# Layer norms of an encoder layer: variance by token as columns, reciprocal root spread by a diagonal matmul

**Trace summary.** How to read it: one execution, slowest core, us unless ns; L and a number is a source line. 1 busy time by engine, 2 the same in 40 slices (tenths; PEclk the granted TensorE clock), 3 DMA queues, 4 the chain that set the end, 5 groups by cost and what they waited for, 6 DMA issues and landing times. The chain is left out here.

```text
span 3805.1 us, 65895 instructions
## 1 busy us (share of the span) xinstructions
PE 3526.8 (93%) x27384; PEld 3004.2 (79%) x27384; DVE 1883.9 (50%) x2785; ACT 1013.5 (27%) x1600; POOL 170.3 (4%) x326
## 2 busy tenths in 40 slices
PE   8999999999799993789999899799979999999997
PEld 7888888887677882779997688688858888888885
DVE  5444544444655304767776343313264445445446
ACT  2111111110433214456665621223141111111102
POOL 0000000000000000432221000000000000000000
PEclk9999999999899996889999999899989999999998
DMA  3100100010235422033333231001011001000101
GB/s 118 49 33 33 48 34 33 33 39 1 95 106 138 134 76 95 1 106 96 91 97 121 100 133 39 28 28 34 28 38 40 33 33 50 33 33 33 50 6 56
DMA packets 86120, 225.67 MB, mean 59 GB/s; under 512 B 6576, under 2 KB 55344, under 8 KB 79664
## 3 DMA queue, kind: packets, MB, share of 16 engines
q1 hardware_dynamic: 80944, 210.91, 16.8%
q10 hardware_dynamic: 4992, 12.06, 0.8%
HBM read 176.07 MB, written 46.87 MB: 59 GB/s over the span
## 5 line engine op out<-in xcount | busy, mean ns | idle before, releaser
L289 DVE TENSOR_TENSOR main_acc<-main_acc,ffn_psum 128x512 f32<-128x512 f32 (+1 forms) x1056 | 617.7, 598 | 853.4 <-PE ffn_psum L205 852.8
L194 PE MATMUL ffn_psum<-x_xh,ffn_wi_h 128*128 128x512 f32 (+1 forms) x2112 | 525.5, 357 | 30.2 <-DVE ffn_wi_l L278 18.2
L194 PE MATMUL ffn_psum<-x_xl,ffn_wi_h 128*128 128x512 f32 (+1 forms) x2112 | 525.2, 357 | 0.0
L194 PE MATMUL ffn_psum<-x_xh,ffn_wi_l 128*128 128x512 f32 (+1 forms) x2112 | 525.1, 357 | 0.0
L194 PEld LDWEIGHTS ffn_psum<-x_xh,ffn_wi_h 128*128 128x128 f32 x2112 | 372.8, 188 | 98.1 <-DVE ffn_wi_l L278 18.6
L194 PEld LDWEIGHTS ffn_psum<-x_xl,ffn_wi_h 128*128 128x128 f32 x2112 | 349.6, 188 | 61.2
L194 PEld LDWEIGHTS ffn_psum<-x_xh,ffn_wi_l 128*128 128x128 f32 x2112 | 349.9, 188 | 60.6
L205 PE MATMUL ffn_psum<-ffn_hid_h,ffn_wo_h 128*128 128x512 f32 (+1 forms) x1056 | 380.4, 360 | 12.5 <-DVE ffn_hid_l L297 10.0
L205 PE MATMUL ffn_psum<-ffn_hid_h,ffn_wo_l 128*128 128x512 f32 (+1 forms) x1056 | 377.7, 358 | 0.0
L205 PE MATMUL ffn_psum<-ffn_hid_l,ffn_wo_h 128*128 128x512 f32 (+1 forms) x1056 | 376.7, 357 | 0.0
L249 ACT CAST ffn_hid_h<-ffn_hid 128x1280 fp32r<-128x1280 f32 x44 | 55.6, 1265 | 1065.7 <-DVE ffn_hid L295 1065.7
(11 more groups left out here) (297 smaller groups left out, 5307.0 us busy)
## 6 DMA issues: line engine op xcount, KB each, us to landing
ffn_w_raw_in<-ffn_w_in_dram SPq DMA_DIRECT2D x44, 1024.0 KB, 5.2
rws_pack<-pack SPq DMA_DIRECT2D x160, 225.0 KB, 3.2
ffn_w_raw_out<-ffn_w_out_dram SPq DMA_DIRECT2D x44, 512.0 KB, 3.6
mixin_w_raw<-mix_w_in_dram SPq DMA_DIRECT2D x27, 512.0 KB, 3.6
pack<-mixin_pack SPq DMA_DIRECT2D x4, 2580.0 KB, 15.8
fin_raw<-ca_w_kv_dram SPq DMA_DIRECT2D x16, 512.0 KB, 3.6
pack<-mixin_pack SPq DMA_DIRECT2D x4, 1920.0 KB, 12.5
proj<-mixin_low ACTq DMA_DIRECT2D x12, 640.0 KB, 3.0
```

The costliest lines, as they stand in the source:

```text
L194: mm = nc.tensor.matmul(ps[:, at + c * BANK:at + c * BANK + tn], w[:, slot, cols], x[:, k, t0:t0 + tn], start=(k == 0 and j == 0), stop=(k ...
L289: nc.vector.tensor_tensor(acc[:, o, t0:t0 + tn], acc[:, o, t0:t0 + tn], ps[:, at:at + tn], ALU.add).then_inc(added, 1)
```

**Starting point.**

| what | value |
|---|---|
| median of three runs | 3808.95 us (3808.92 to 3813.78) |
| profiled execution, its span | 3806.89 us, 3805.1 us |
| busy over the span: PE, DVE, ACT | 93%, 50%, 27% |
| granted TensorE clock, mean | 0.967 |
| centre L497, in all four norms | 20 instructions, 2281 ns median |
| variance matmul L487 in the last norm | 80 records, 425 ns mean |
| root L544 in the last norm | 5 instructions, 466 ns mean |

**Computes.**

```python
def _layer_norm(x, g, b, eps=LN_EPS):
    mu = jnp.mean(xf, axis=-1, keepdims=True)
    var = jnp.mean(jnp.square(xf - mu), axis=-1, keepdims=True)
    return ((xf - mu) * lax.rsqrt(var + eps) * g + b).astype(x.dtype)

def layer(x, mem, l):
    x = _layer_norm(alpha * x + 0.5 * _swiglu(x, ...), ...)
    x = _layer_norm(alpha * x + _token_mix(x, ...), ...)
    x = _layer_norm(alpha * x + _memory_attn(x, mem, ...), ...)
    x = _layer_norm(alpha * x + 0.5 * _swiglu(x, ...), ...)
```

**Change tried.** The variance matmul takes the squares as weights and one column of the 1/1024 matrix, so that 128 tokens land on 128 partitions: two columns for a step. Root and reciprocal work on these two columns. ScalarE multiplies an identity by each column, and TensorE spreads the two diagonals over all partitions with the same 1/1024 matrix (the factor 1024 is taken up in the root). VectorE multiplies by the spread result in PSUM. ScalarE does five affines, VectorE three, and the low part of the step before now stands ahead of the multiplication.

```diff
         def var_ps(s):
-            return ps[:, (2 + s % 2) * BANK:(2 + s % 2) * BANK + NT]
+            return ps[:, (2 + s % 2) * BANK:(2 + s % 2) * BANK + 2]
...
+            def variance(s):
                 pe.wait_ge(squared, s + 1)
                 if s >= 2:
                     pe.wait_ge(rooted, s - 1)
-                for k in range(KT):
-                    mm = nc.tensor.matmul(var_ps(s), ones[:], squares[:, s % 2, k, :], start=(k == 0), stop=(k == KT - 1))
+                for i in range(2):
+                    for k in range(KT):
+                        mm = nc.tensor.matmul(var_ps(s)[:, i:i + 1], squares[:, s % 2, k, i * P:(i + 1) * P], ones[:, 0:1],
+                                              start=(k == 0), stop=(k == KT - 1))
                 mm.then_inc(var_done, 1)
+
+            def spread_out(s):
+                pe.wait_ge(diag_set, 2 * s + 2)
+                if s >= 2:
+                    pe.wait_ge(scaled, s - 1)
+                for i in range(2):
+                    mm = nc.tensor.matmul(rstd_ps(s)[:, i * P:(i + 1) * P], ones[:], diag[:, s % 2, i * P:(i + 1) * P], start=True, stop=True)
+                mm.then_inc(spread, 1)
+
+            mean(0)
+            mean(1)
+            for s in range(steps):
+                variance(s)
+                if s + 2 < steps:
+                    mean(s + 2)
+                spread_out(s)
...
+            def invert(s):
+                dve.wait_ge(rooted, s + 1)
+                nc.vector.reciprocal(rstd[:, s % 2], root[:, s % 2]).then_inc(rstd_set, 1)
+
             def normalise(s):
-                dve.wait_ge(rooted, s + 1)
-                nc.vector.reciprocal(rstd[:, s % 2, :], rstd[:, s % 2, :]).then_inc(rstd_done, 1)
-                dve.wait_ge(rstd_done, s + 1)
+                dve.wait_ge(spread, s + 1)
                 dve.wait_ge(squared, s + 1)
                 nc.vector.tensor_tensor(acc[:, :, tok(s)], acc[:, :, tok(s)],
-                                        rstd[:, s % 2, :].unsqueeze(1).broadcast_to([P, KT, NT]), ALU.mult).then_inc(scaled, 1)
+                                        rstd_ps(s).unsqueeze(1).broadcast_to([P, KT, NT]), ALU.mult).then_inc(scaled, 1)
                 dve.wait_ge(scaled, s + 1)
-                for k in range(HALF, KT):
+                for k in range(ON_ACT, KT):
...
             for s in range(steps):
                 if s + 1 < steps:
                     centre(s + 1)
-                normalise(s)
+                invert(s)
                 if s >= 1 and out_d is None:
                     finish(s - 1)
+                normalise(s)
...
+            def root_of(s):
+                act.wait_ge(var_done, s + 1)
+                if s >= 2:
+                    act.wait_ge(rstd_set, s - 1)
+                nc.scalar.activation(root[:, s % 2], var_ps(s), ACT.Sqrt, bias=eps[:], scale=1.0 / D ** 2).then_inc(rooted, 1)
+
+            def diagonal(s):
+                act.wait_ge(rstd_set, s + 1)
+                if s >= 2:
+                    act.wait_ge(spread, s - 1)
+                for i in range(2):
+                    nc.scalar.activation(diag[:, s % 2, i * P:(i + 1) * P], ident[:], ACT.Copy, scale=rstd[:, s % 2, i:i + 1]).then_inc(diag_set, 1)
+
             square(0)
             for s in range(steps):
-                act.wait_ge(var_done, s + 1)
-                if s >= 2:
-                    act.wait_ge(scaled, s - 1)
-                nc.scalar.activation(rstd[:, s % 2, :], var_ps(s), ACT.Sqrt, bias=eps[:]).then_inc(rooted, 1)
+                root_of(s)
                 if s + 1 < steps:
                     square(s + 1)
+                diagonal(s)
                 act.wait_ge(scaled, s + 1)
-                for k in range(HALF):
+                for k in range(ON_ACT):
...
                 if out_d is None:
-                    act.wait_ge(affine_v, HALF * (s + 1))
-                    act.wait_ge(affine_a, HALF * (s + 1))
+                    act.wait_ge(affine_v, (KT - ON_ACT) * (s + 1))
+                    act.wait_ge(affine_a, ON_ACT * (s + 1))
                     nc.scalar.copy(xh[:, :, tok(s)], acc[:, :, tok(s)]).then_inc(high, 1)
```

More of the change, by code:

```diff
@@ L440, in _, with norm_phase @@
                 steps(dve, low_part)
-def norm_phase(nc, tag, acc, ones, vecs, gain, bias, tokens=T, scale=1.0, xh=None, xl=None, after=1.0, out_d=None, weights=None,
+def norm_phase(nc, tag, acc, ones, vecs, gain, bias, ident_d, tokens=T, scale=1.0, xh=None, xl=None, after=1.0, out_d=None, weights=None,
                keys=None, kv_d=None, keys_in=None):
@@ L451, in norm_phase @@
         squares = m.sb("squares", [P, 2, KT, NT])
-        rstd = m.sb("rstd", [P, 2, NT])
+        ident, diag = m.sb("ident", [P, P]), m.sb("diag", [P, 2, NT])
+        root, rstd = m.sb("root", [P, 2, 2]), m.sb("rstd", [P, 2, 2])
         eps = m.sb("eps", [P, 1])
@@ L455, in norm_phase @@
         mean_done, centred, squared, var_done = m.sem("mean_done"), m.sem("centred"), m.sem("squared"), m.sem("var_done")
-        rooted, rstd_done, scaled, affine_a, affine_v = m.sem("rooted"), m.sem("rstd_done"), m.sem("scaled"), m.sem("affine_a"), m.sem("affine_v")
-        high, low, const_set, stored = m.sem("high"), m.sem("low"), m.sem("const_set"), m.sem("stored")
-        HALF = KT // 2
+        rooted, rstd_set, diag_set, spread = m.sem("rooted"), m.sem("rstd_set"), m.sem("diag_set"), m.sem("spread")
+        scaled, affine_a, affine_v = m.sem("scaled"), m.sem("affine_a"), m.sem("affine_v")
+        high, low, const_set, stored, ident_in = m.sem("high"), m.sem("low"), m.sem("const_set"), m.sem("stored"), m.sem("ident_in")
+        ON_ACT = 5
         block = ctx.enter_context(nc.Block())
@@ L467, in var_ps, with rstd_ps @@
         def var_ps(s):
-            return ps[:, (2 + s % 2) * BANK:(2 + s % 2) * BANK + NT]
+            return ps[:, (2 + s % 2) * BANK:(2 + s % 2) * BANK + 2]
+        def rstd_ps(s):
+            return ps[:, (4 + s % 2) * BANK:(4 + s % 2) * BANK + NT]
         @block.tensor
@@ L485, in _ @@
                     pe.wait_ge(rooted, s - 1)
-                for k in range(KT):
-                    mm = nc.tensor.matmul(var_ps(s), ones[:], squares[:, s % 2, k, :], start=(k == 0), stop=(k == KT - 1))
+                for i in range(2):
+                    for k in range(KT):
+                        mm = nc.tensor.matmul(var_ps(s)[:, i:i + 1], squares[:, s % 2, k, i * P:(i + 1) * P], ones[:, 0:1],
+                                              start=(k == 0), stop=(k == KT - 1))
                 mm.then_inc(var_done, 1)
+            def spread_out(s):
[12 more added lines that the diff above has]
+                spread_out(s)
         @block.vector
         def _(dve):
-            nc.vector.memset(eps[:], LN_EPS / scale ** 2).then_inc(const_set, 1)
+            nc.vector.memset(eps[:], LN_EPS / scale ** 2 / D ** 2).then_inc(const_set, 1)
             def centre(s):
@@ L531, in _ @@
             act.wait_ge(const_set, 1)
+            act.wait_ge(ident_in, 16)
             def square(s):
@@ L559, in _ @@
             def _(sp):
+                sp.dma_start(ident[:], ident_d).then_inc(ident_in, 16)
                 weights.start(sp)
@@ L565, in _ @@
             def _(sp):
+                sp.dma_start(ident[:], ident_d).then_inc(ident_in, 16)
                 for s in range(steps):
-                    sp.wait_ge(affine_a, HALF * (s + 1))
-                    sp.wait_ge(affine_v, HALF * (s + 1))
+                    sp.wait_ge(affine_a, ON_ACT * (s + 1))
+                    sp.wait_ge(affine_v, (KT - ON_ACT) * (s + 1))
                     sp.dma_start(out_d[:, :, tok(s)], acc[:, :, tok(s)]).then_inc(stored, 16)
@@ L2179, in build @@
     v_d = nc.dram_tensor("values", (P, 4, D), F32, kind="Internal").ap()
+    at, width = CONST["ident"]
+    ident_d = a["consts"][:, at:at + width]
     with ExitStack() as ctx:
@@ L2192, in build @@
             weights = LinearWeights(nc, parts, "mixin", a["mix_w_in"])
-            norm_phase(nc, "ln1", acc, mean_ones, vecs, VEC["ln_ffn1_g"], VEC["ln_ffn1_b"], scale=0.5, xh=xh, xl=xl, weights=weights)
+            norm_phase(nc, "ln1", acc, mean_ones, vecs, VEC["ln_ffn1_g"], VEC["ln_ffn1_b"], ident_d, scale=0.5, xh=xh, xl=xl, weights=weights)
             mixin_phase(nc, weights, a, xh, xl, acc[:], resid_d, proj_d, pack_d, vecs, side_d[0], side_d[1])
@@ L2218, in build @@
                     weights = LinearWeights(nc, hold, "wq", a["ca_w_q"])
-                    norm_phase(nc, "ln2", acc, mean_ones, vecs, VEC["ln_mix_g"], VEC["ln_mix_b"], xh=xh, xl=xl, weights=weights,
+                    norm_phase(nc, "ln2", acc, mean_ones, vecs, VEC["ln_mix_g"], VEC["ln_mix_b"], ident_d, xh=xh, xl=xl, weights=weights,
                                keys=keys, kv_d=kv_d, keys_in=keys_in)
                     linear_phase(nc, "wq", weights, KT, xh, xl, TOKEN_CHUNKS, "keep", q)
-                at, width = CONST["ident"]
```

(6 more changed lines are left out.)

**Predicted.** It took ScalarE's serial loop to bound the first two norms and a chain with VectorE waiting the last: +6.4 us each for two, 0 for the third, +5.5 for the last, +18 in sum, 3827 us, range 3811 to 3841.

**After the run.** The edit cost 0.95% of the run time.

The change makes the kernel slower: 3847.1 us median (3843.11 to 3852.2, four runs) against 3810.09 for the kernel before, a ratio of 1.0095 (95% interval 1.008 to 1.011), or 37 us. The profiled execution took 3849.54 us with a span of 3847.7; before it was 3806.89.

What follows compares the result with a forecast made beforehand.

Steps and rivals of the forecast that it cites:

- VectorE loses 2.1 us of work a step: In the four norms: a two-column reciprocal and one affine of about 0.35 us moved away cut VectorE's work by 2.1 us a step.
- The rival by which VectorE's work sets the pace: Four norms: diagonal and spread hide, 20 steps save 2.1 us each, ending at 3767 us; faster by over 0.2% given 0.07.
- The diagonals stand behind the next square: In the norms, scaling waits for ScalarE's diagonals, 0.9 us, behind the next step's square, and TensorE's spread, 0.65 us.
- A step of the first norm, put at 10.7 us: First and second norm: ScalarE becomes a serial loop from root to cast, 10.7 us against 9.8, and 8.6 in end steps.
- The one-column variance is no slower than the 3.7 us of before: TensorE's variance in the norms, 16 one-column matmuls, taken as no slower than 3.7 us; if slower, it costs more.
- the first scaling of a norm: First and second norm: the first scaling comes 1.9 us later, behind the next square and the third mean.
- a forecast of 5.5: Last norm: a step of 9.1 us against 7.6, with a late first step and a shorter last one, costs +5.5 us.
- the second 10.0 for 6.4: Second norm, like the first: ScalarE's serial loop and the later first scaling cost +6.4 us for each norm.
- The third norm comes out even, from a step near 12 us before: Third norm: VectorE also scales the residual, step near 12 us; the gain about pays for the late start: 0.
- The fifth affine on ScalarE: First and second norm: counted in ScalarE's serial loop as one of five affines taking 2.6 us together.

**Why the prediction was right in direction and wrong in size.**

The forecast was slower by 18 us, 3827, with a range up to 3841; the kernel came out slower by 37, at 3847.

The main cause is that the root's result now takes a longer way (root, reciprocal, two diagonals, a spread on TensorE) whose parts stand behind other work in each engine's list, while the one-column variance matmuls leave TensorE at a lower clock, so that this other work is itself slower. The four norms, with what follows their fifth scaling, grew by 36 us. With 128 columns moved in the variance, the kernel lost 25 us for 37; with the diagonals and the spread put first, it still lost 38; with both it lost 13; and with both and four affines on ScalarE it lost 3, within the error of none.

Step by step:

- *VectorE loses 2.1 us of work a step, and the time isn't there to be had.* Right, with 1.9 us by the traces. The reciprocal fell from 1750 to 166 ns, the affines from 1.38 to 1.06 us, and VectorE then stood idle ahead of the scalings, 19.5 us in the last norm alone. The rival by which VectorE's work sets the pace, 3767 us, was far off.
- *The diagonals stand behind the next square.* Right, and their sizes were near: 0.69 us for 0.9, and 0.61 to 0.71 for the spread at the full clock for 0.65 (1.22 at the lower). A step of the first norm, put at 10.7 us, took 10.2 where the clock didn't lengthen it.
- *The one-column variance is no slower than the 3.7 us of before, and nothing is put in for the matmuls behind it.* This is the step that failed, though its own number held: at the full clock the variance took 3.63 to 3.73. What wasn't seen is what follows it. The granted clock behind it was 0.70 where it had been 1.00, the mean matmul took 5.1 to 6.8 us for 3.6 in ten cases of twelve, and the spread stood behind that mean. So the first scaling of a norm came 3.4 us late, not 1.9. Steps of the second norm reached 12.5 us and of the last 10.8. The last norm cost 10.3 us for a forecast of 5.5, the second 10.0 for 6.4. With 128 columns moved, where these means are back at 3.62, the norms sum to 13 us less, and the first, second and last cost 6.0, 6.4 and 4.3 us for a forecast of 6.4, 6.4 and 5.5.
- *The third norm comes out even, from a step near 12 us before.* The second step that failed, and not by the clock, since with 128 columns the norm still cost 6.2 us. Its two middle steps took 11.06 and 11.07 us before, since the scaling of the residual takes 1.23 us, not the 2.2 that lie between 12 and the 9.8 of the first norm. After, all steps took 10.6 to 10.7, so the middle ones gained 0.5 us or less. The first, which held no low part before, and the last, which held no centre, rose from 8.6 and 8.9 to 10.6, because the low part and the scaling of the residual, which follow the cast of the step before, now stand ahead of the scaling. With the late start the norm cost 7.9 us for 0. Of these, 1.7 us lie ahead of any changed matmul: its first pair of means took 8.83 us for 7.14. No run ties that to the change, as the same pair took 7.14 in the run with four affines and the second norm's pair took 8.72 before the change.
- *The fifth affine on ScalarE.* In the sum as one of five in 2.6 us, and sized about right: five took 2.57 us and four 2.07. With it back on VectorE and all else as changed the kernel took some 8 us less, not all of which is shown to be the affine's; with the other two causes gone the traces show about 5.

The Trainium skill, in "TensorE: Matmul & The Clock Gate", Part 1, says that the lower clock is the default and that activity releases it. The trace agrees in a thin stretch of the changed kernel's first norm: from 990 to 995 us TensorE was busy for 0.84 of 5 us, and from 995 to 1000 us the granted clock was 0.50. But the fall behind the one-column matmuls came after a stretch in which the records show TensorE busy for 3.79 of 3.80 us; with 128 columns in the same place the clock stayed at 1.00. So here the busy time of the records alone did not tell which level followed.

The Trainium skill, on the same page in "Architectural detail: the array is 16× 32×32, not 1× 128×128", says that TensorE can pull weight loads ahead of running matmuls and that ScalarE and VectorE work strictly in order. The trace agrees on TensorE: in the changed kernel's first norm a spread whose diagonals were ready at 964.21 us started its weight load at 966.10, behind the loads of the mean ahead of it and 0.4 us before that mean's last matmul ended.

What stays open: the last 3 us, which the error covers. In that last run, with both edits and four affines, the traces show the third norm still 3.7 us above the kernel before and the last 1.9 us above it. In the third, 1.5 us lie in the first scaling, behind a first pair of means of 8.83 us, and 2.2 in the steps, where the scaling waits for the low part and the residual ahead of it and not for the spread: in one step the spread ended at 2767.95 us and the scaling began at 2769.82. What that order costs is not shown, as no run put the low part back.

**What to carry to other kernels.**

Before work is moved from a busy engine to a chain of short steps, write out each engine's list and ask what the new steps stand behind; an engine that loses 2 us a step gives nothing if it then waits. A matmul made narrow may cost the matmuls behind it more than itself: look at the granted clock of the next stretch, not at its own duration. And test two causes together as well as apart, since here putting the spread first was worth nothing until the clock was back.

**What the runs showed of the hardware.**

The 16 variance matmuls of a step took 3.63 to 3.73 us with one column and 3.73 to 3.84 with 128, both at the full clock: 32 records for the same 32 weight loads, which took 3.65 us either way. So at this size the narrow form saved about 0.1 us on TensorE. It did cost clock: 0.70 in the stretch behind it, 1.00 with 128 columns there, and over the first norm's steps 0.73 against 0.88.
